# Hybrid decoder layer on 8 cores: top-k threshold searched in scores scaled by a power of two, with constant steps

## The chip, the cores and the metric

One Trainium2 chip, all 8 of its cores. Every core runs the same program on two of the sixteen sequences. The time is that of the slowest core, in microseconds (us). Each core has TensorE (PE, matmuls), VectorE (DVE), ScalarE (ACT), GpSimd (POOL) and SyncE (SP, which issues the DMAs); each engine works through its own instructions in order and waits on semaphores for the others.

## What is computed

One layer over x of 16 x 2048 x 1024, float32: a norm, one input projection, sparse attention and a Mamba-2 mixer side by side, an output projection, then an MLP with squared relu. The change lies in the choice of keys for the attention. Each query keeps the 256 causal keys with the highest index score:

```python
dots = jnp.einsum("bthd,bsd->bths", qib, k_idx_f) * (IDX_DIM ** -0.5)
score = jnp.einsum("bth,bths->bts", wb, jax.nn.relu(dots))
causal = key_pos[None, :] <= q_pos[:, None]
score = jnp.where(causal[None], score, -jnp.inf)
_, idx = lax.top_k(score, n_sel)
k_sel = jax.vmap(lambda kb, ib: kb[ib])(k, idx)
```

## The kernel before

A tile is 128 queries, a pair is two neighbouring tiles (a = 0 and 1). A core has two sequences of 16 tiles, so 16 pairs: p = 0 to 7 are the first sequence, 8 to 15 the second. The score row of tile i of a sequence has (i + 1) x 128 columns, so pair 1 has rows of 384 and 512 columns, pair 7 rows of 1920 and 2048. The kernel doesn't sort. It searches, for each query, a threshold that 256 scores reach, by 26 halvings (N_BIS), and then adds -30000 to the logits of all keys below it. Pairs 0 and 8 have at most 256 keys and need no search (`chosen(p)` is false).

The stages that matter here:

- I, the index scores. TensorE multiplies the index queries and keys (L654) into PSUM in units of up to 512 columns and two heads; ScalarE takes their relu into one of two buffers `rr` (L1002); VectorE multiplies by the head's weight and adds up in `S2` (L1272). ScalarE writes a buffer only when VectorE has finished with the unit two before, and TensorE writes its banks only when ScalarE has read them. After a tile's last unit VectorE takes the row's largest absolute value (L1279) and adds the causal mask to the last 128 columns (L1282).
- T, the search, all on VectorE: the power of two under the maximum (L1289), a table of its 32 halvings for each tile (L1294), and the first `thp` (L1298). A step counts, for each tile, the scores that reach the threshold (L1305, with an accumulator), takes the step's width where the count is high enough (L1308, into `uw`), adds it to the lowered threshold (L1312, into `thr`) and lowers that for the step after (L1314, into `thp`). At the end the mask is written (L1326, `negm`), on which the attention of this pair waits (L676).
- AT is the attention, A the input projection, S and X the Mamba mixer, O the output projection, U and D the MLP (L843 up, L855 down); F and O2 end a pair. GpSimd squares the MLP's relu (L1482) and does the mixer's elementwise work (L1417 to L1454).

One list, `order`, written out at build time, is walked by every engine. For most p it weaves the score stage of pair p with the MLP's up projection of pair p - 2 and half of the mixer of pair p - 1; then comes the search T(p) on VectorE, while TensorE does the attention of pair p - 1, the down projection, the mixer and the input projection of pair p + 1; then the scores of pair p + 1 begin. VectorE does nothing but I and T in this part. After the last pair the attention follows its search with nothing between.

All waits on an engine go through a small class that leaves out a wait for a value already waited for.

## Time and profile before

| | |
|---|---|
| median of 3 runs | 2875.57 us (2871.61 to 2889.02) |
| the profiled execution | 2877.31 us |
| its slowest core (core 5) | span 2875.8 us |
| spans of the 8 cores | 2847.7 to 2875.8 us |
| PE busy | 2234.0 us, 78% |
| DVE busy | 1906.7 us, 66% |
| ACT busy | 1547.9 us, 54% |
| POOL busy | 1144.4 us, 40% |
| mean granted TensorE clock, core 5 | 0.896 |

All rows are of core 5. A group row reads: line, engine, operation, output and input shapes, number of instructions | busy us in all, mean ns of one | idle us of the engine before them and what ended it. A windows row reads: the stretch and its length, busy us (and instructions) of PE, PE's weight load, DVE, ACT and POOL, the granted clock, the DMA share, GB/s. A waits row reads: who waited for whom: us in all, times, the longest. A row in order of time reads: start, us (both in us), engine, line, operation, shapes, how many were merged, and in brackets the idle time before it and what ended it. The time that a row gives a small instruction includes what it stood blocked after its start.

### The profile page before, as it was taken

What the parts mean: (1) busy time and instruction counts of PE and PEld (TensorE: products, weight loads), DVE (VectorE), ACT (ScalarE), POOL (GpSimd) and SP (SyncE); (2) the same over time, 40 slices, a digit from 0 to 9 for tenths busy, and PEclk for the clock granted to TensorE, in tenths of its full rate; (3) what the DMA queues carried; (4) which work ended last, traced back from release to release, by engine and by line L of the source; (5) the groups of instructions that cost most, each with busy time, mean ns of one, the idle gap of its engine ahead of it and who ended that gap; (6) DMA issues with size and microseconds to landing.
All of it is one profiled execution on the core that took longest, in us unless ns stands there. A gap on an engine that the chain in (4) does not pass through costs nothing.

```text
span 2875.8 us, 46660 instructions; the slowest of 8 cores (2847.7 to 2875.8 us)
## 1 busy us (share of the span) xinstructions
PE 2234.0 (78%) x14629; PEld 1365.0 (47%) x14629; DVE 1906.7 (66%) x3147; ACT 1547.9 (54%) x2771; POOL 1144.4 (40%) x916
## 2 busy tenths in 40 slices
PE   1552788989798896887979797979898787782967
PEld 0331545555554635436346555556464635431525
DVE  1128276878989999998005466787989999998000
ACT  3233556565565565564655656555566566552641
POOL 1015344536363523614236363636362433621523
PEclk9875998989898898998989899989899898995978
DMA  9989975555554535435345656555464544421446
GB/s 279 284 260 197 202 220 186 194 181 183 183 176 155 183 126 176 132 134 182 132 161 183 214 186 203 180 202 176 169 191 152 175 136 166 140 98 59 154 139 212
DMA packets 159634, 507.61 MB, mean 177 GB/s; under 512 B 15521, under 2 KB 45217, under 8 KB 156322
## 3 DMA queue, kind: packets, MB, share of 16 engines
q1 hardware_dynamic: 148354, 489.42, 52.7%
q0 software_dynamic: 11040, 15.21, 3.5%
q8 instruction: 124, 2.03, 0.3%
q14 instruction: 116, 0.95, 0.1%
HBM read 480.45 MB, written 42.99 MB: 182 GB/s over the span
## 4 chain that ended last, share of the span: by engine, by line
DVE 34%; PE 34%; ACT 11%; issue 9%; DMA 7%; POOL 3%; SPq 1%; DVEq 1%; ACTq 0%; POOLq 0%
DVE arena L1305 21%; PE be L855 7%; PE be L843 7%; DVE arena L1272 6%; PE be L568 5%; DMA arena<-wblk 3%; PE be L821 3%; DMA arena<-x 3%; PE al L679 2%; DVE arena L1314 2%; DVE arena L1312 2%; PE al L695 2%; DVE arena L1308 2%; PE al L676 1%; PE be L631 1%
## 5 line engine op out<-in xcount | busy, mean ns | idle before, releaser
L1305 DVE TENSOR_SCALAR_CACHE_REDUCE arena<-arena 128x384 int8<-128x384 f32 (+6 forms) x728 | 1045.4, 1473 | 0.8 <-issue 0.8
L1272 DVE SCALAR_TENSOR_TENSOR arena<-arena 128x512 f32<-128x512 f32 (+3 forms) x320 | 360.8, 1136 | 364.8 <-ACT arena L1002 341.5
L843 PE MATMUL be<-arena 128*128 128x256 bf16 x4096 | 509.4, 284 | 15.9 <-ACT arena L1162 9.8
L855 PE MATMUL be<-arena 128*128 128x512 bf16 x2048 | 500.4, 384 | 6.2 <-DMA arena<-wblk 6.2
L1482 POOL TENSOR_TENSOR arena<-arena 128x512 bf16<-128x512 f32 x256 | 306.8, 1204 | 434.2 <-ACT arena L1162 433.2
L1015 ACT ACTIVATE arena<-al 128x1024 bf16<-128x1024 f32 x272 | 278.1, 1022 | 346.1 <-PE al L679 217.6
L843 PEld LDWEIGHTS be<-arena 128*128 128x128 bf16 x4096 | 406.2, 102 | 102.2 <-issue 39.4
L568 PE MATMUL be<-arena 128*128 128x256 bf16 x2048 | 278.7, 305 | 106.6 <-ACT arena L1135 89.4
L855 PEld LDWEIGHTS be<-arena 128*128 128x128 bf16 x2048 | 201.4, 99 | 246.3 <-issue 21.2
L568 PEld LDWEIGHTS be<-arena 128*128 128x128 bf16 x2048 | 221.2, 109 | 165.8 <-issue 115.9
L1162 ACT ACTIVATE arena<-be 128x512 f32<-128x512 f32 x256 | 152.6, 597 | 191.9 <-PE be L843 174.8
L1465 POOL TENSOR_TENSOR arena<-arena 128x512 bf16<-128x512 f32 x32 | 40.6, 1268 | 396.8 <-ACT arena L1024 396.8
L1002 ACT ACTIVATE arena<-al 128x1024 f32<-128x1024 f32 (+3 forms) x160 | 143.5, 898 | 98.7 <-DVE arena L1272 98.2
L676 PE MATMUL al<-arena 64*128 64x512 bf16 x544 | 107.8, 388 | 111.8 <-ACT arena L1015 68.8
L1312 DVE TENSOR_TENSOR arena<-arena 128x2 f32<-128x2 f32 x364 | 127.9, 351 | 65.0 <-DVE arena L1308 65.0
L679 PE MATMUL al<-arena 128*128 128x512 bf16 x544 | 168.7, 393 | 0.0
L695 PE MATMUL al<-arena 128*128 128x512 bf16 x544 | 166.4, 388 | 0.9 <-ACT arena L1015 0.6
L1314 DVE TENSOR_TENSOR arena<-arena 128x2 f32<-128x2 f32 x364 | 130.1, 357 | 39.9 <-DVE arena L1312 2.4
L1308 DVE SCALAR_TENSOR_TENSOR arena<-arena 128x2 f32<-128x2 f32 x364 | 122.5, 337 | 39.6 <-DVE arena L1305 1.8
L821 PE MATMUL be<-arena 128*128 128x512 bf16 x512 | 131.6, 422 | 6.1 <-ACT arena L1110 5.9
L676 PEld LDWEIGHTS al<-arena 64*128 64x128 bf16 x544 | 29.8, 93 | 223.5 <-issue 223.4
L1473 POOL TENSOR_TENSOR arena<-arena 128x1024 f32<-128x1024 f32 x32 | 75.1, 2348 | 145.5 <-ACT arena L1135 145.5
(183 smaller groups left out, 3179.9 us busy)
## 6 DMA issues: line engine op xcount, KB each, us to landing
arena<-wblk SPq DMA_DIRECT2D x752, 512.0 KB, 4.5
arena<-x SPq DMA_DIRECT2D x64, 512.0 KB, 4.9
arena<-w_up SPq DMA_DIRECT2D x16, 1024.0 KB, 12.2
out<-arena SPq DMA_DIRECT2D x32, 512.0 KB, 3.0
arena<-w_in SPq DMA_DIRECT2D x8, 1408.0 KB, 15.4
wblk<-arena SPq DMA_DIRECT2D x16, 512.0 KB, 12.2
wblk<-w_down POOLq DMA_DIRECT2D x16, 512.0 KB, 50.9
wblk<-arena POOLq DMA_DIRECT2D x8, 704.0 KB, 13.6
```

Of the source, the lines that this page charges most:

```text
L568: mm = e.matmul(out=bb(bank)[:, col:col + 256], lhsT=wv[:, kc, c0:c0 + 128], rhs=uT[:, kc, :], start=(kc == 0), stop=(kc == 7))
L679: mm = e.matmul(out=ab(g), lhsT=negm[:, a, j * 128:(j + 1) * 128], rhs=I4, start=False, stop=(i - j > 1))
L695: mm = e.matmul(out=ab(2 + g), lhsT=v1[:, tile_at(j - 1), 64 * g:64 * g + 128], rhs=E_sb[n % 2][:, g, :], start=(j == 1), stop=(j == i + 1))
L821: mm = e.matmul(out=bb(2 * a + nh), lhsT=mixT[:, 4 * cg + c4, a * 128:(a + 1) * 128], rhs=w[:, c4, :], start=(cg == 0 and c4 == 0), stop=( ...
L843: mm = e.matmul(out=bb(k % 2)[:, f * 256:(f + 1) * 256], lhsT=wv[:, kc, f * 128:(f + 1) * 128], rhs=hnT[:, kc, :], start=(kc == 0), stop=( ...
L855: mm = e.matmul(out=bb(2 * a + nh), lhsT=aT[:, 4 * fg + f4, a * 128:(a + 1) * 128], rhs=w[:, f4, :], start=(fg == 0 and f4 == 0), stop=(fg ...
L1015: e.activation(out=flat(E_sb[n % 2]), in_=ab(0, 2), func=AF.Exp, scale=0.125).then_inc(a_E, 1)
L1272: e.scalar_tensor_tensor(out=Sc, in0=rr[n % 2][:, half, 0:wd], scalar=wI[p % 2][:, a, h:h + 1], in1=pert[:, c:c + wd] if h == 0 else Sc, o ...
L1305: e.tensor_scalar(out=junk8[:, a, 0:n], in0=S2[:, a, 0:n], scalar1=thr[:, a:a + 1], scalar2=None, op0=ALU.is_ge, op1=ALU.add, accum_out=cn ...
L1312: e.tensor_tensor(out=thr, in0=uw, in1=thp, op=ALU.add).then_inc(v_th, 1)
L1314: e.tensor_tensor(out=thp, in0=thr, in1=wtab[:, :, k + 2], op=ALU.subtract).then_inc(v_thp, 1)
L1482: e.tensor_tensor(out=aT[:, 2 * k:2 * k + 2, :].rearrange("p a b -> p (a b)"), in0=r32[k % 2], in1=r32[k % 2], op=ALU.mult).then_inc(o_aT, 1)
```

## The change

The scores are scaled once, so that the steps of the search are the same constants for every query. In the score stage, after the maximum of a tile, VectorE now takes its power of two (one column), forms from it with integer arithmetic the power of two that brings the maximum to between a half and one, and multiplies the row by it: one pass over all but the last 128 columns, and one instruction that scales these and adds the mask. The table `wtab`, `thp` and the semaphores v_w and v_thp go. A step of the search is two counts, a compare and multiply with immediates (`uw`) and one instruction that adds -w and `uw` to the threshold; the next count waits for it.

```diff
--- before.py
+++ after.py
@@ -241,8 +241,8 @@
     ss2, sd2, r2 = sm(2), sm(2), sm(2)
     ss3, sd3, r3 = sm(2), sm(2), sm(2)
     maxS, M2 = sm(2), sm(2)
-    wtab = sm(64).rearrange("p (a b) -> p a b", a=2)
-    thr, thp, cnt, uw, tha, thf = sm(2), sm(2), sm(2), sm(2), sm(2), sm(2)
+    scl = sm(2)
+    thr, cnt, uw, tha, thf = sm(2), sm(2), sm(2), sm(2), sm(2)
     misc = sm(8)
 
     ring = [take(BF16, [128, 2048]) for _ in range(N_RING)]
@@ -397,9 +397,9 @@
         sem("a_kiT"))
     p_xbc, a_xbc, o_halo = sem("p_xbc"), sem("a_xbc"), sem("o_halo")
     p_v, a_v, p_z, a_z = sem("p_v"), sem("a_v"), sem("p_z"), sem("a_z")
-    p_idx, a_relu, v_S, v_max, v_T, v_w, v_cnt, v_uw, v_th, v_thp, v_tf, v_negm = (
-        sem("p_idx"), sem("a_relu"), sem("v_S"), sem("v_max"), sem("v_T"), sem("v_w"), sem("v_cnt"), sem("v_uw"),
-        sem("v_th"), sem("v_thp"), sem("v_tf"), sem("v_negm"))
+    p_idx, a_relu, v_S, v_max, v_T, v_cnt, v_uw, v_th, v_tf, v_negm = (
+        sem("p_idx"), sem("a_relu"), sem("v_S"), sem("v_max"), sem("v_T"), sem("v_cnt"), sem("v_uw"),
+        sem("v_th"), sem("v_tf"), sem("v_negm"))
     p_qk, a_E, p_pv, a_lnS, a_rec, a_osb, o_mixA = (
         sem("p_qk"), sem("a_E"), sem("p_pv"), sem("a_lnS"), sem("a_rec"), sem("a_osb"), sem("o_mixA"))
     o_dtin, a_dt, o_a, p_cs, a_cst, a_ex, o_dte, o_negcs, a_dte, o_ddt = (
@@ -1273,48 +1273,51 @@
                                        in1=pert[:, c:c + wd] if h == 0 else Sc, op0=ALU.mult,
                                        op1=ALU.add).then_inc(v_S, 1)
             if kk == len(units(i)) - 1:
-                Sd = S2[:, a, nn - 128:nn]
+                Sd, tri = S2[:, a, nn - 128:nn], consts[:, CO_NEGTRI:CO_NEGTRI + 128]
                 dve.wait_ge(v_S, 2 * IU[u + 1])
-                if chosen(p):
-                    e.tensor_reduce(out=maxS[:, a:a + 1], in_=S2[:, a, 0:nn], axis=AX.X, op=ALU.max,
+                if not chosen(p):
+                    e.tensor_tensor(out=Sd, in0=Sd, in1=tri, op=ALU.add).then_inc(v_T, 1)
+                else:
+                    q = 2 * (p - p // NPS - 1) + a
+                    m, m2, sc = maxS[:, a:a + 1], M2[:, a:a + 1], scl[:, a:a + 1]
+                    e.tensor_reduce(out=m, in_=S2[:, a, 0:nn], axis=AX.X, op=ALU.max,
                                     apply_absolute_value=True).then_inc(v_max, 1)
-                    dve.wait_ge(v_max, 3 * (p - p // NPS - 1) + a + 1)
-                e.tensor_tensor(out=Sd, in0=Sd, in1=consts[:, CO_NEGTRI:CO_NEGTRI + 128], op=ALU.add).then_inc(v_T, 1)
+                    dve.wait_ge(v_max, 3 * q + 1)
+                    e.tensor_scalar(out=m2.bitcast(I32), in0=m.bitcast(I32), scalar1=0x7F800000, scalar2=None,
+                                    op0=ALU.bitwise_and).then_inc(v_max, 1)
+                    dve.wait_ge(v_max, 3 * q + 2)
+                    e.tensor_scalar(out=sc.bitcast(I32), in0=m2.bitcast(I32), scalar1=-1, scalar2=0x7E800000,
+                                    op0=ALU.mult, op1=ALU.add).then_inc(v_max, 1)
+                    dve.wait_ge(v_max, 3 * q + 3)
+                    e.tensor_scalar(out=S2[:, a, 0:nn - 128], in0=S2[:, a, 0:nn - 128], scalar1=sc, scalar2=None,
+                                    op0=ALU.mult)
+                    e.scalar_tensor_tensor(out=Sd, in0=Sd, scalar=sc, in1=tri, op0=ALU.mult,
+                                           op1=ALU.add).then_inc(v_T, 1)
 
         def stage_T(p):
             i0 = 2 * p % nt
             if chosen(p):
                 q = p - p // NPS - 1
-                dve.wait_ge(v_max, 3 * q + 2)
-                e.tensor_scalar(out=M2.bitcast(I32), in0=maxS.bitcast(I32), scalar1=0x7F800000, scalar2=None,
-                                op0=ALU.bitwise_and).then_inc(v_max, 1)
                 e.memset(thr, 0.0).then_inc(v_th, 1)
-                dve.wait_ge(v_max, 3 * q + 3)
-                for a in range(2):
-                    e.tensor_scalar(out=wtab[:, a, :], in0=consts[:, CO_POW:CO_POW + 32], scalar1=M2[:, a:a + 1],
-                                    scalar2=2.0, op0=ALU.mult, op1=ALU.mult).then_inc(v_w, 1)
-                dve.wait_ge(v_w, 2 * (q + 1))
-                dve.wait_ge(v_th, q * (N_BIS + 1) + 1)
-                e.tensor_tensor(out=thp, in0=thr, in1=wtab[:, :, 1], op=ALU.subtract).then_inc(v_thp, 1)
                 dve.wait_ge(v_T, 2 * (p + 1))
                 for k in range(N_BIS):
-                    t = q * N_BIS + k
+                    t, w = q * N_BIS + k, 2.0 ** -(k + 1)
                     dve.wait_ge(v_th, t + q + 1)
                     for a in range(2):
                         n = (i0 + a + 1) * 128
                         e.tensor_scalar(out=junk8[:, a, 0:n], in0=S2[:, a, 0:n], scalar1=thr[:, a:a + 1], scalar2=None,
                                         op0=ALU.is_ge, op1=ALU.add, accum_out=cnt[:, a:a + 1]).then_inc(v_cnt, 1)
                     dve.wait_ge(v_cnt, 2 * (t + 1))
-                    e.scalar_tensor_tensor(out=uw, in0=cnt, scalar=float(topk) - 0.5, in1=wtab[:, :, k], op0=ALU.is_ge,
-                                           op1=ALU.mult).then_inc(v_uw, 1)
+                    e.tensor_scalar(out=uw, in0=cnt, scalar1=float(topk) - 0.5, scalar2=2 * w, op0=ALU.is_ge,
+                                    op1=ALU.mult).then_inc(v_uw, 1)
                     dve.wait_ge(v_uw, t + 1)
-                    dve.wait_ge(v_thp, t + q + 1)
-                    e.tensor_tensor(out=thr, in0=uw, in1=thp, op=ALU.add).then_inc(v_th, 1)
-                    dve.wait_ge(v_th, t + q + 2)
-                    e.tensor_tensor(out=thp, in0=thr, in1=wtab[:, :, k + 2], op=ALU.subtract).then_inc(v_thp, 1)
+                    e.scalar_tensor_tensor(out=thr, in0=thr, scalar=-w, in1=uw, op0=ALU.add,
+                                           op1=ALU.add).then_inc(v_th, 1)
+                dve.wait_ge(v_th, (q + 1) * (N_BIS + 1))
                 e.scalar_tensor_tensor(out=tha, in0=thr, scalar=-1.0, in1=thr, op0=ALU.mult,
                                        op1=ALU.max).then_inc(v_tf, 1)
-                e.tensor_tensor(out=thf, in0=thr, in1=wtab[:, :, N_BIS], op=ALU.subtract).then_inc(v_tf, 1)
+                e.tensor_scalar(out=thf, in0=thr, scalar1=2.0 ** -N_BIS, scalar2=None,
+                                op0=ALU.subtract).then_inc(v_tf, 1)
                 dve.wait_ge(v_tf, 3 * q + 2)
                 e.scalar_tensor_tensor(out=thf, in0=tha, scalar=-2.4e-7, in1=thf, op0=ALU.mult,
                                        op1=ALU.add).then_inc(v_tf, 1)
```

## Rows read from the trace of the kernel before

**Rows 1.** The page's part 4: the chain's share of the span, by engine.

```profile
DVE 34%; PE 34%; ACT 11%; issue 9%; DMA 7%; POOL 3%; SPq 1%; DVEq 1%; ACTq 0%; POOLq 0%
```

**Rows 2.** Groups by line: three small instructions of VectorE, score matmuls of TensorE.

```profile
L1312 DVE TENSOR_TENSOR arena<-arena 128x2 f32<-128x2 f32 x364 | 127.9, 351 | 65.0 <-DVE arena L1308 65.0
...
L1314 DVE TENSOR_TENSOR arena<-arena 128x2 f32<-128x2 f32 x364 | 130.1, 357 | 39.9 <-DVE arena L1312 2.4
L1308 DVE SCALAR_TENSOR_TENSOR arena<-arena 128x2 f32<-128x2 f32 x364 | 122.5, 337 | 39.6 <-DVE arena L1305 1.8
...
L654 PE MATMUL al<-arena 64*128 64x512 bf16 (+3 forms) x320 | 58.6, 363 | 43.4 <-ACT arena L1002 43.4
```

**Rows 3.** Windows: pair 2, then pair 7, with each engine's busy time.

```profile
343.00:491.00 148.00, 120.88 (x849) 78.28 (x848) 99.93 (x212) 82.63 (x162) 67.42 (x55) 0.95 0.69 208
1153.00:1354.00 201.00, 168.76 (x1086) 100.39 (x1086) 187.02 (x229) 114.81 (x196) 83.84 (x65) 0.91 0.47 154
```

**Rows 4.** TensorE's waits: 966 to 1153, 1153 to 1354, 1354 to 1515 us.

```profile
PE al L654 <- ACT arena L1002: 6.6, 2, 4.1
...
PE al L654 <- ACT arena L1002: 16.3, 2, 13.9
...
PE be L843 <- ACT arena L1162: 5.3, 1, 5.3
```

**Rows 5.** TensorE's waits: 2277 to 2460 us, then 2460 to 2657 us.

```profile
PE al L654 <- ACT arena L1002: 6.5, 3, 4.1
...
PE al L676 <- DVE arena L1326: 40.8, 1, 40.8
...
PE al L654 <- ACT arena L1002: 12.7, 2, 8.9
```

**Rows 6.** VectorE in order of time, two search steps of pair 6.

```profile
1133.79 0.16 DVE L1308 SCALAR_TENSOR_TENSOR arena<-arena 128x2 f32<-128x2 f32 x1
1134.12 0.16 DVE L1312 TENSOR_TENSOR arena<-arena 128x2 f32<-128x2 f32 x1 [0.17 <-DVE arena L1308]
1134.39 0.16 DVE L1314 TENSOR_TENSOR arena<-arena 128x2 f32<-128x2 f32 x1
1134.47 1.94 DVE L1305 TENSOR_SCALAR_CACHE_REDUCE arena<-arena 128x1664 int8<-128x1664 f32 x1
...
1138.52 1.03 DVE L1308 SCALAR_TENSOR_TENSOR arena<-arena 128x2 f32<-128x2 f32 x1
1139.72 1.05 DVE L1312 TENSOR_TENSOR arena<-arena 128x2 f32<-128x2 f32 x1 [0.17 <-DVE arena L1308]
```

**Rows 7.** GpSimd in order of time, the same stretch.

```profile
1138.49 1.04 POOL L1482 TENSOR_TENSOR arena<-arena 128x512 bf16<-128x512 f32 x1 [1.14 <-ACT arena L1162]
1139.49 1.26 POOL L1423 TENSOR_TENSOR arena<-arena 128x512 bf16<-128x512 f32 x1
```

**Rows 8.** ScalarE in order of time, end of pair 7's search.

```profile
1355.00 0.60 ACT L1002 ACTIVATE arena<-al 128x512 f32<-128x512 f32 x1 [6.84 <-DVE arena L1272]
```

**Rows 9.** VectorE at the start of the searches of pairs 5, 6, 7.

```profile
835.54 0.29 DVE L1282 TENSOR_TENSOR arena<-arena 128x128 f32<-128x128 f32 x1
...
839.36 1.67 DVE L1305 TENSOR_SCALAR_CACHE_REDUCE arena<-arena 128x1408 int8<-128x1408 f32 x1
...
1010.04 1.24 DVE L1289 TENSOR_SCALAR arena<-arena 128x2 int32<-128x2 int32 x1
...
1199.09 1.27 DVE L1282 TENSOR_TENSOR arena<-arena 128x128 f32<-128x128 f32 x1
...
1201.23 2.21 DVE L1305 TENSOR_SCALAR_CACHE_REDUCE arena<-arena 128x1920 int8<-128x1920 f32 x1
```

**Rows 10.** GpSimd at the start of pair 6's search.

```profile
1009.95 1.29 POOL L1423 TENSOR_TENSOR arena<-arena 128x512 bf16<-128x512 f32 x1 [3.22 <-ACT arena L1076]
```

**Rows 11.** VectorE's groups with shapes kept apart: one-tensor passes.

```profile
L1326 DVE TENSOR_SCALAR arena<-arena 128x1920 bf16<-128x1920 f32 x2 | 2.4, 1220 | 0.4 <-DVE arena L1319 0.4
...
L1223 DVE TENSOR_SCALAR arena<-arena 32x128 f32<-32x128 f32 x8 | 1.6, 268 | 0.0
```

## The prediction

> **What bounds the kernel now.** I began with the chain of work that ended last [rows 1]: VectorE and TensorE carry it with 34% each, so neither bounds the whole run. The groups of the page come next [rows 2]. The count over the scores (L1305) is VectorE's main work. Behind it stand three instructions on two columns, 364 of each: L1308, L1312 and L1314. Their means are 337 to 357 ns, where an undisturbed one takes 160 [rows 6]: 380 us of VectorE together. The question is where VectorE's time is the kernel's time.
>
> Two stretches answer that [rows 3]. A pair of tiles early in a sequence (pair 2) takes 148 us with VectorE busy for 100. Pair 7 takes 201 us with VectorE busy for 187. The score rows grow by 256 columns a pair, so VectorE takes over late in each sequence. How much of it TensorE feels is in its waits [rows 4, 5]. It waits for the relu copies (L1002), which wait for score buffers that VectorE frees after its search: 4.1 and 2.5 us in the stretch that begins with the scores of pair 6, 13.9 and 2.4 for pair 7, and 5.3 for pair 8 (named L1162, but ScalarE's queue stood for 6.8 us behind the relu L1002 [rows 8]). The second sequence has the same at pair 14 (6.5), at pair 15 (12.7, the longest 8.9), and at its end 40.8 us with nothing else to run. All of TensorE's idle time ahead of its score matmuls (L654) is 43.4 us [rows 2], and 42.1 of it are these, so in the pairs before 6 and 14 time saved on VectorE is worth next to nothing. **These waits, not VectorE's busy share, limit what the change can pay.**
>
> **The search step.** In an undisturbed step [rows 6] L1308 starts at 1133.79, L1312 at 1134.12, L1314 at 1134.39 and the next count at 1134.47: 0.68 us from L1308 to the count. From L1308 to L1312 are 0.33 us with two waits (v_uw, v_thp), from L1312 to L1314 0.27 with one, and the count follows L1314 by 0.08 with none. The change drops L1314 and the wait on v_thp, but puts the wait for v_th ahead of the count. So the new step is 0.27 + 0.27 = 0.54: it saves 0.14 to 0.15 us, 3.8 in 26 steps. Behind the new wait on VectorE stands only the count, which needs the value anyway. The bounds: nothing, if the count, which reads its threshold through a pointer, restarts slower than L1314 did; 0.34, if the wait cost nothing. I take the row with the same wait.
>
> The Trainium skill (VectorE: DVE Perf Modes, "The DRAIN you can't avoid" and "Rules for kernel authors") says that semaphores between chained instructions cost nothing extra and that only the number of instructions counts. By it the step would save one whole instruction of 0.16 us, 4.2 in a search and not 3.8; the two waits of 0.33 against the one of 0.27 in the rows speak against it.
>
> **The port.** The other part of the means is blocking. L1308 at 1138.52 lasts 1.03 us and ends with GpSimd's multiply of 1138.49; L1312 then lasts 1.05 us and ends with the next one of 1139.49 [rows 6, 7]. Over all steps L1314 loses 357 - 161 = 196 ns on average [rows 2], 5.1 us in 26 steps. With it gone nobody loses that: the count, 1.94 us on 1664 columns behind each step, keeps its rate beside GpSimd. The ends are 0, if the block only moves to the next small instruction, and 5.1. I take all of it, because the next small one stands behind two counts of 1 to 2 us each, by when a multiply of 1.0 to 1.3 us is over. L1308 becomes a one-tensor instruction with immediates. It could stop contending, but L1289, also one tensor of 128x2, lasted 1.24 us at 1010.04 and ended with GpSimd's at 1009.95 + 1.29 [rows 9, 10]. So it blocks as before: 0, with 4.6 us a search (L1308's 176 ns x 26) as the other end.
>
> **The start of a search.** From the end of L1282 to the first count are 3.5 us in pair 5 (835.83 to 839.36) and 0.9 in pair 7 (1200.36 to 1201.23) [rows 9]; the exponent, two table rows and the first thp are in it, blocked in pair 5. What stays is one memset and one wait, about 0.25 us by the spacings in the search [rows 6]. Saved: 3.3 in pair 5, 0.6 in pair 7; pair 6 lies between, 1.9. A search thus saves 3.8 + 5.1 + this: 12.2, 10.8 and 9.5 us in pairs 5, 6 and 7.
>
> **What is added,** inside the score stage of each tile: after the maximum, two instructions on one column with a wait each, at 0.27 us [rows 6], so 0.54 a tile; and the pass that scales the tile. It is one-tensor float32. L1326 on 1920 columns takes 1.22 us, and L1223 on 128 columns 0.27 [rows 11]: some 0.20 fixed, less 0.08 overlap, and 1920 columns per us. Both tiles of pair 5 have 1280 + 1408 = 2688 columns to scale, pair 6 3200, pair 7 3712: 1.6, 1.9 and 2.2 us. The masked addition of L1282 becomes a multiply and add over the same 128 columns, no change. Blocks of the passes by GpSimd: nothing to 1.3 us a pass; the passes of L1326 in the row met none, L1289 met one, and I take 0.5 a pair. A pair pays 3.2, 3.5 and 3.8 us. In the early pairs this lies in VectorE's idle time [rows 3], at nothing; its full price there, if that cover is gone, is 2.2 us in pair 1 (1.1 for the chain, 640 columns, 0.5 of blocks) to 3.0 in pair 4 (2176 columns), some 20 over the eight early pairs. The other end for the pass is the rate of the counts, 1664 columns in 1.94 us [rows 6], which would double the 5.0 us that the columns of pairs 5 to 7 take, +10 over both sequences. The semaphores that go are worth nothing by themselves: no engine but VectorE waited on them, and no DMA moves. After the last step the subtraction of L1317 gets an immediate in place of a table column, for a like instruction on the same two columns.
>
> **The sum, sequence one** (gains against the profiled run). Pair 5's search ends 12.2 us less some 2.2 of its additions earlier (the rest falls in gaps): 10. TensorE's 4.1 and 2.5 us at pair 6 are then gone, and it is the one behind: only 6.6 arrive. The last tile's chain (1.9) is exposed, 4.7 remain; the search adds 10.8: 15.5. At pair 7 TensorE now comes 6.6 earlier, VectorE 15.5: of 13.9 us of wait 5.0 remain, so VectorE still binds and 15.5 arrive. VectorE pays 3.8 and saves 9.5: 21.2. TensorE, 15.5 less 1.8 for the first tile's chain ahead, can take another 5.3 at pair 8: **19**. **Sequence two:** 6.5 arrive at pair 14, 4.6 remain, the search makes it 15.4. The wait of 8.9 plus those 6.5 is just used up. Then -3.8 and +9.5 make 21.1, and 40.8 us of wait stand at its end: **21**. Together 40. The profiled run lasted 2877.3 us (span 2875.8), 1.7 over the median of 2875.6. 2877.3 - 40 is 2837; I forecast **2836**, 1.4% down.
>
> **Rivals.**
> *A: TensorE becomes the bound sooner, or the blocks move.* If half of L1314's blocking moves to its neighbours and the step saves 2 us instead of 3.8, each search loses 4.4, and the same sum gives 11 + 12: **2853**. For it: GpSimd's multiplies come end to end, so that L1312 was blocked right behind L1308 [rows 6, 7]. Against: the long counts between.
> *B: the multiply with immediates, or the small instructions altogether, stop contending.* Another 4.6 a search, which by the same sum brings 4.6 more in each sequence: **2827**. For: one input less. Against: L1289's row.
> The Trainium skill (SBUF: State Buffer, "Who interferes with whom") has a one-input instruction contend only in a two-port mode; here a 128x2 one did wait [rows 9, 10].
> *C: contention is conserved.* GpSimd holds the port as long as before; each hold is met by someone, and the new long passes meet it where GpSimd is densest, under the squares. Then the 5.1 of blocking stays, each tile pays 1.3 for its pass, and the chain ahead of the next tile's relus reaches TensorE also in early pairs. A late search saves 3.8 + 1.9, its stage pays 5.7: nothing gained, and the eight early pairs, a third of whose price I let through, pay 1.5 each: **2888**, slower. It decides from the point where a pair's additions exceed about 6 us.
> *D: little arrives,* because the count restarts slower behind its own wait (0.25 us a step more than I count, which eats the 3.8 and half of the 5.1): each search is worth 6.4 less, 5 or 6 arrive in each sequence, **2866**.
>
> **How the numbers follow.** The forecast holds 0.62, A 0.20, B 0.06, C 0.04, D 0.08. From 2818 (B with everything undisturbed) to 2862 (A, plus the doubled passes) leaves out D, C and a little of each. A change under 1%, 29 us, can hardly be told from none here. All of B, nine tenths of the forecast and a fifth of A lie below 2847: faster 0.66. C splits between same and slower: slower 0.03, same 0.31.
>
> **What would show it.** A search step of two counts and two small instructions, 0.54 us from the first small one to the next count; the two small ones still near 340 ns on average; 28 passes of 0.3 to 1.2 us in place of the tables; no wait of TensorE at pair 6 and some 5 us at pair 7; L1002's wait at pair 8 gone; the 40 us at the end shorter by no more than what VectorE gained against TensorE. I am wrong if a step is not shorter by 0.14 when undisturbed, if the passes run at the rate of the counts, or if TensorE's early pairs grow.

## The result and the profile after

| | before | after |
|---|---|---|
| median of 16 runs | 2888.16 us | 2868.88 us |
| profiled execution | 2877.31 us | 2868.61 us |
| ratio, 95% interval | | 0.9914 [0.9885, 0.9944] |
| mean span of the cores in the profile | 2866.1 us | 2845.2 us |

The change makes the kernel faster by 0.9%, some 25 us; the forecast was 1.4%, 40 us. In some executions of either kernel, and of those below, one die runs at a lower clock for longer; ratios leave these out, medians don't, so the ratio is the number to compare.

The slowest core of the profiled execution is core 6 at a clock of 0.874. The chain's share by engine, to be held against [rows 1], is given for that core first and then for core 5, the core of [rows 1], at nearly its old clock (0.900, before 0.896):

```profile
PE 48%; DVE 18%; ACT 14%; issue 9%; DMA 7%; POOL 2%; SPq 2%; ACTq 0%; DVEq 0%; POOLq 0%
```

```profile
PE 39%; DVE 28%; ACT 13%; issue 10%; DMA 6%; POOL 2%; SPq 0%; DVEq 0%; ACTq 0%; POOLq 0%
```

On core 5 VectorE fell from 34% of the chain to 28% and TensorE rose from 34% to 39%: the change did take work off the path, and the path moved. The larger shift on core 6 (18% and 48%) can't be put down to the change, since that core's TensorE also had the lower clock. (The chain changes from core to core, so it gives a direction and no size.)

Everything from here is core 5 again, where the span went from 2875.8 to 2834.7 us. In the new code the count is L1308, `uw` L1311, `thr` L1314; the maximum L1283, the exponent L1286 and L1289, the scaling pass L1292, the multiply with mask L1294; the end of a search is L1317, L1319, L1322 and the mask L1329. GpSimd's square is L1485. First VectorE in order of time: the end of a tile of pair 6, then of the second tile with the start of the search, then one undisturbed step.

```profile
969.66 1.89 DVE L1283 TENSOR_REDUCE arena<-arena 128x1 f32<-128x1664 f32 x1
971.65 0.15 DVE L1286 TENSOR_SCALAR arena<-arena 128x1 int32<-128x1 int32 x1
971.91 0.15 DVE L1289 TENSOR_SCALAR arena<-arena 128x1 int32<-128x1 int32 x1
972.17 1.02 DVE L1292 TENSOR_SCALAR arena<-arena 128x1536 f32<-128x1536 f32 x1
973.11 1.35 DVE L1294 SCALAR_TENSOR_TENSOR arena<-arena 128x128 f32<-128x128 f32 x1
...
996.93 1.75 DVE L1292 TENSOR_SCALAR arena<-arena 128x1664 f32<-128x1664 f32 x1
998.60 0.34 DVE L1294 SCALAR_TENSOR_TENSOR arena<-arena 128x128 f32<-128x128 f32 x1
998.89 0.06 DVE L1301 MEMSET arena<- 128x2 f32 x1
999.13 1.95 DVE L1308 TENSOR_SCALAR_CACHE_REDUCE arena<-arena 128x1664 int8<-128x1664 f32 x1 [0.18 <-DVE arena L1301]
...
1009.82 1.95 DVE L1308 TENSOR_SCALAR_CACHE_REDUCE arena<-arena 128x1664 int8<-128x1664 f32 x1
...
1013.88 0.17 DVE L1311 TENSOR_SCALAR arena<-arena 128x2 f32<-128x2 f32 x1
1014.16 0.16 DVE L1314 SCALAR_TENSOR_TENSOR arena<-arena 128x2 f32<-128x2 f32 x1
1014.44 1.95 DVE L1308 TENSOR_SCALAR_CACHE_REDUCE arena<-arena 128x1664 int8<-128x1664 f32 x1
```

And GpSimd beside the two tile ends:

```profile
972.30 2.01 POOL L1443 TENSOR_TENSOR arena<-arena 128x512 f32<-128x512 f32 x1
...
996.53 1.27 POOL L1426 TENSOR_TENSOR arena<-arena 128x512 bf16<-128x512 f32 x1 [3.22 <-ACT arena L1076]
```

An undisturbed step takes 0.56 us from L1311 to the count (1013.88 to 1014.44), where it was 0.68 [rows 6]; with its counts it takes 4.62 us (from 1009.82). The two integer instructions on one column are never disturbed. The pass is: in the first tile it runs free (1.02 us for 1536 columns), GpSimd's L1443 stretches to 2.01 us beside it (its shortest is 1.26), and then the multiply with mask, 0.34 us when nothing holds it, ends only at 974.46, just after GpSimd's end at 974.31. In the second tile the pass itself stands until GpSimd's 996.53 + 1.27 = 997.80 and lasts 1.75 us, while the multiply behind it takes only 0.34. Whichever of the two comes second pays. The groups say how often; this is VectorE before:

```profile
L1282 DVE TENSOR_TENSOR arena<-arena 128x128 f32<-128x128 f32 x32 | 14.9, 465 | 3.7 <-DVE arena L1279 0.5
...
L1319 DVE SCALAR_TENSOR_TENSOR arena<-arena 128x2 f32<-128x2 f32 x14 | 2.3, 161 | 1.5
...
L1315 DVE SCALAR_TENSOR_TENSOR arena<-arena 128x2 f32<-128x2 f32 x14 | 2.2, 154 | 0.0
...
L1326 DVE TENSOR_SCALAR arena<-arena 128x640 bf16<-128x640 f32 x2 | 1.5, 738 | 0.7 <-DVE arena L1319 0.7
```

and after:

```profile
L1311 DVE TENSOR_SCALAR arena<-arena 128x2 f32<-128x2 f32 x364 | 129.7, 356 | 39.9 <-DVE arena L1308 1.4
L1314 DVE SCALAR_TENSOR_TENSOR arena<-arena 128x2 f32<-128x2 f32 x364 | 106.4, 292 | 40.4 <-DVE arena L1311 3.2
...
L1294 DVE SCALAR_TENSOR_TENSOR arena<-arena 128x128 f32<-128x128 f32 x28 | 29.6, 1059 | 0.0
...
L1322 DVE SCALAR_TENSOR_TENSOR arena<-arena 128x2 f32<-128x2 f32 x14 | 7.7, 549 | 1.5
L1317 DVE SCALAR_TENSOR_TENSOR arena<-arena 128x2 f32<-128x2 f32 x14 | 6.3, 447 | 1.8 <-DVE arena L1314 0.6
...
L1329 DVE TENSOR_SCALAR arena<-arena 128x640 bf16<-128x640 f32 x2 | 5.4, 2710 | 0.4 <-DVE arena L1322 0.4
...
L1292 DVE TENSOR_SCALAR arena<-arena 128x256 f32<-128x256 f32 (+13 forms) x28 | 32.1, 1148 | 3.0
```

The masked addition of 465 ns became a multiply of 1059: 28 times 0.6 us, 17 us. The 28 passes take 32.1 us; at the prediction's rate (30,464 columns at 1920 per us, 0.2 fixed) they would take 21.5. Of the last instructions of a search, L1317 and L1322 were L1315 and L1319 before. They stood undisturbed in this profile (154 and 161 ns) and now take 447 and 549: the search ends earlier and its end lies beside other work of GpSimd. The first mask pass of pairs 2 and 10 (640 columns) grew from 0.74 to 2.71 us.

Now TensorE. Its score matmuls that waited for ScalarE's relu, one by one in order of time, in the score stages of pairs 6 and 7; the kernel before first:

```profile
968.89 0.61 PE L654 MATMUL al<-arena 64*128 64x512 bf16 x2 [4.12 <-ACT arena L1002]
...
991.50 0.61 PE L654 MATMUL al<-arena 64*128 64x512 bf16 x2 [2.51 <-ACT arena L1002]
...
1156.02 0.61 PE L654 MATMUL al<-arena 64*128 64x512 bf16 x2 [13.85 <-ACT arena L1002]
...
1179.70 0.39 PE L654 MATMUL al<-arena 64*128 64x512 bf16 x2 [2.44 <-ACT arena L1002]
```

```profile
978.06 0.61 PE L654 MATMUL al<-arena 64*128 64x512 bf16 x2 [4.28 <-ACT arena L1002]
...
1133.16 0.61 PE L654 MATMUL al<-arena 64*128 64x512 bf16 x2 [4.60 <-ACT arena L1002]
...
1158.31 0.61 PE L654 MATMUL al<-arena 64*128 64x512 bf16 x2 [5.32 <-ACT arena L1002]
```

These are two kinds. The one at a stage's start is VectorE's lateness from the search: 4.12 is gone, 13.85 became 4.60. The one in the middle comes when VectorE works through the end of the first tile before it frees a buffer: **2.51 became 4.28, and 2.44 became 5.32.** There the additions stand on TensorE's own path, though not alone: without them the two are 3.31 and 3.08 (e1_raw below), so at pair 6 some 0.8 of the rise of 1.8 is TensorE coming earlier. In the second sequence the middle ones went from 1.95 to 4.04 (pair 14) and from 3.84 to 4.48 (pair 15). What remains later in the waits of the whole stretch: at pair 8, and at the end ([rows 4, 5] had 5.3 and 40.8):

```profile
PE be L843 <- ACT arena L1162: 3.5, 1, 3.5
...
PE al L676 <- DVE arena L1329: 36.8, 1, 36.8
```

And VectorE now waits for TensorE, ahead of the scores of pair 6 and, summed over that score stage, for 7.2 us, where it never waited for ScalarE's relu before:

```profile
947.41 1.62 DVE L1272 SCALAR_TENSOR_TENSOR arena<-arena 128x512 f32<-128x512 f32 x2 [3.38 <-ACT arena L1002]
```

```profile
DVE arena L1272 <- ACT arena L1002: 7.2, 3, 3.4
```

**Where the time went, pair by pair.** From the starts and ends in the trace I worked out three stretches of each late pair: from the first score product (L1272) to the first count; from there to the end of the mask; and the gap to the next pair's first product. Means over the 8 cores, in us; before and after over two profiles each (those of experiments e5 and e6 with them).

| pair | before | after | e1_raw | e2_thp | e4_20steps | e8_pipe |
|---|---|---|---|---|---|---|
| 5 | 44.2 / 126.6 / 0 | 48.2 / 114.8 / 2.3 | 43.1 / 119.1 / 1.6 | 46.0 / 126.1 / 0 | 48.2 / 94.0 / 22.6 | 45.8 / 110.7 / 6.7 |
| 6 | 46.1 / 139.4 / 0 | 51.4 / 131.3 / 0.1 | 47.6 / 133.2 / 0 | 48.4 / 137.9 / 0 | 51.7 / 102.6 / 18.8 | 50.3 / 125.3 / 0 |
| 7 | 48.1 / 153.4 / 0 | 51.6 / 147.5 / 0 | 47.8 / 149.6 / 0 | 51.7 / 152.6 / 0 | 55.3 / 111.9 / 13.8 | 50.8 / 141.8 / 0 |
| 13 | 45.1 / 126.8 / 0 | 48.3 / 114.8 / 1.6 | 43.1 / 119.8 / 1.1 | 46.7 / 127.9 / 0 | 48.2 / 94.0 / 22.3 | 45.8 / 110.7 / 5.6 |
| 14 | 45.3 / 137.9 / 0 | 51.7 / 131.2 / 0 | 46.9 / 130.5 / 0 | 48.9 / 138.1 / 0 | 52.3 / 102.6 / 19.4 | 50.9 / 125.0 / 1.2 |
| 15 | 48.1 / 149.7 | 51.2 / 144.4 | 49.7 / 145.0 | 51.7 / 148.1 | 55.3 / 112.8 | 51.5 / 139.0 |

The searches are shorter by 11.8, 8.1, 5.9, 12.0, 6.7 and 5.3 us, 8.3 on average. The score stages are longer by 4.0, 5.3, 3.5, 3.2, 6.4 and 3.1. The pairs' full lengths, from one pair's first product to the next and again as means over the cores and two profiles, show the rest: pair 4 is shorter by 4.1 us and pair 12 by 2.9, pairs 2, 3, 10 and 11 together by 3.2, pairs 8 and 9 are longer by 3.0 together, and **pair 1 is longer, 143.2 us after 136.1**. Only pair 1 of the early ones stands clear of the scatter of the cores (2.5 us before and 4.2 after, as a standard deviation).

### The profile page after: what moved, and what is told of

Read it like the earlier page. It is cut to its first block, busy times and chain, and to the rows that moved or that the text cites. A ratio compares the mean times of both kernels' runs of the same rounds, so it can differ in the third digit from the quotient of the medians.

```text
span 2867.0 us, 45883 instructions; the slowest of 8 cores (2833.1 to 2867.0 us)
## 1 busy us (share of the span) xinstructions
PE 2275.0 (79%) x14524; PEld 1382.0 (48%) x14629; DVE 1849.7 (65%) x2811; ACT 1545.9 (54%) x2771; POOL 1153.2 (40%) x916
## 4 chain that ended last, share of the span: by engine, by line
PE 48%; DVE 18%; ACT 14%; issue 9%; DMA 7%; POOL 2%; SPq 2%; ACTq 0%; DVEq 0%; POOLq 0%
PE be L855 11%; DVE arena L1308 8%; PE be L843 7%; PE be L568 7%; DVE arena L1272 7%; PE be L821 4%; PE al L679 4%; PE al L695 3%; DMA arena<-x 3%; PE al L676 2%; DMA arena<-wblk 2%; PE be L631 2%; PE be L762 1%; ACT arena L1135 1%; ACT arena L1126 1%
## 5 line engine op out<-in xcount | busy, mean ns | idle before, releaser
L1308 DVE TENSOR_SCALAR_CACHE_REDUCE arena<-arena 128x384 int8<-128x384 f32 (+6 forms) x728 | 1048.2, 1477 | 48.6 <-DVE arena L1314 3.2
L1272 DVE SCALAR_TENSOR_TENSOR arena<-arena 128x512 f32<-128x512 f32 (+3 forms) x320 | 362.3, 1142 | 427.2 <-ACT arena L1002 404.5
L843 PE MATMUL be<-arena 128*128 128x256 bf16 x4096 | 516.2, 286 | 12.9 <-ACT arena L1162 9.7
L1485 POOL TENSOR_TENSOR arena<-arena 128x512 bf16<-128x512 f32 x256 | 308.3, 1211 | 395.0 <-ACT arena L1162 393.7
L568 PE MATMUL be<-arena 128*128 128x256 bf16 x2048 | 280.5, 306 | 107.6 <-ACT arena L1135 89.4
L1311 DVE TENSOR_SCALAR arena<-arena 128x2 f32<-128x2 f32 x364 | 136.1, 374 | 39.9 <-DVE arena L1308 1.4
L1314 DVE SCALAR_TENSOR_TENSOR arena<-arena 128x2 f32<-128x2 f32 x364 | 110.0, 302 | 40.4 <-DVE arena L1311 3.2
## 6 DMA issues: line engine op xcount, KB each, us to landing
arena<-w_up SPq DMA_DIRECT2D x16, 1024.0 KB, 11.9
wblk<-w_down POOLq DMA_DIRECT2D x16, 512.0 KB, 48.9
```

The source lines that it names most:

```text
L568: mm = e.matmul(out=bb(bank)[:, col:col + 256], lhsT=wv[:, kc, c0:c0 + 128], rhs=uT[:, kc, :], start=(kc == 0), stop=(kc == 7))
L843: mm = e.matmul(out=bb(k % 2)[:, f * 256:(f + 1) * 256], lhsT=wv[:, kc, f * 128:(f + 1) * 128], rhs=hnT[:, kc, :], start=(kc == 0), stop=( ...
L1272: e.scalar_tensor_tensor(out=Sc, in0=rr[n % 2][:, half, 0:wd], scalar=wI[p % 2][:, a, h:h + 1], in1=pert[:, c:c + wd] if h == 0 else Sc, o ...
L1308: e.tensor_scalar(out=junk8[:, a, 0:n], in0=S2[:, a, 0:n], scalar1=thr[:, a:a + 1], scalar2=None, op0=ALU.is_ge, op1=ALU.add, accum_out=cn ...
L1485: e.tensor_tensor(out=aT[:, 2 * k:2 * k + 2, :].rearrange("p a b -> p (a b)"), in0=r32[k % 2], in1=r32[k % 2], op=ALU.mult).then_inc(o_aT, 1)
```

## The experiments

Theory M: the added work in the score stage costs more than counted, through GpSimd. Theory H: VectorE gets its time back, but TensorE has taken over by then. Where the expectations name others, they say what these are. The edits are against the kernel after, except where said.

**e1_raw: the additions taken out.** No exponent, no pass; the mask is added as before. The search then runs on unscaled scores, its thresholds mean nothing, and the last threshold is moved so far down that every causal key is kept: this kernel leaves the choice of keys out and is there for its time alone.

```diff
-                    dve.wait_ge(v_max, 3 * q + 1)
-                    e.tensor_scalar(out=m2.bitcast(I32), ...
-                    e.tensor_scalar(out=sc.bitcast(I32), ...
-                    e.tensor_scalar(out=S2[:, a, 0:nn - 128], ...
-                    e.scalar_tensor_tensor(out=Sd, in0=Sd, scalar=sc, in1=tri, ...
+                    dve.wait_ge(v_max, q + 1)
+                    e.tensor_tensor(out=Sd, in0=Sd, in1=tri, op=ALU.add).then_inc(v_T, 1)
```

> The changed kernel without its additions in the score stage: no exponent, no scaling pass, the mask added as in the kernel before; the search on unscaled scores, so its thresholds mean nothing, and the mask threshold is moved far down so that every causal key is kept. Theory M (the additions cost more than forecast, because the instruction behind the pass meets GpSimd): the undisturbed cores end 8 to 14 us earlier than in the changed kernel (which has about 2842 us, 25 under the kernel before), ratio to the kernel before about 0.987. Theory H (TensorE's headroom is used up, the additions fall into gaps): 0 to 3 us, ratio 0.990 to 0.991.

Ratio to before 0.9853 [0.9813, 0.9893], against 0.9914 for the whole change: the mean span of the cores over the runs is 2829.6 us, after 2845.4. So the additions cost 16 us at the end, a little more than the 8 to 14 expected; the two ratios' intervals just overlap. In the table they lengthen the six late score stages by 5.1, 3.8, 3.8, 5.2, 4.8 and 1.5 us, 4.0 on average; pair 1 takes 137.3 us. TensorE's waits in the middle of the stages fall to 3.31 (pair 6) and 3.08 us (pair 7) on core 5, from 4.28 and 5.32: the additions stood there. The stage of pair 6 still takes 47.6 us without them, where 46.1 less the old start of the search (1.9) is 44.2: the other 3.4 us I put down to TensorE's pace. Both theories have a part.

**e2_thp: the third small instruction put back,** with its wait, from a constant table; all else as after.

```diff
+                e.tensor_tensor(out=thp, in0=thr, in1=cw[:, :, 1], op=ALU.subtract).then_inc(v_thp, 1)
...
-                    e.scalar_tensor_tensor(out=thr, in0=thr, scalar=-w, in1=uw, ...
+                    dve.wait_ge(v_thp, t + q + 1)
+                    e.tensor_tensor(out=thr, in0=uw, in1=thp, op=ALU.add).then_inc(v_th, 1)
+                    dve.wait_ge(v_th, t + q + 2)
+                    e.tensor_tensor(out=thp, in0=thr, in1=cw[:, :, k + 2], op=ALU.subtract).then_inc(v_thp, 1)
```

> The changed kernel with the third small instruction of each step put back as a two-tensor subtraction, and the wait ahead of it (the count follows it without a wait); everything else as changed. If the forecast's step is right, a late search gets 8 to 9 us longer again (0.1 us a step undisturbed, 0.2 us of blocking), and with the additions still there the kernel loses all of its gain: ratio 0.997 to 1.004. Theory H: the kernel loses only what TensorE could use, about half, ratio 0.995. If the blocking had only moved to the neighbours in the changed kernel, the search gets 3 us longer, ratio 0.994.

Ratio 1.0054 [1.0029, 1.0079]: slower than the kernel before, and just above the 0.997 to 1.004 expected. The mean span is 2885.1 us, 40 above the kernel after. The six late searches are longer than after's by 11.3, 6.6, 5.1, 13.1, 6.9 and 3.7, 7.8 on average. So the shorter step alone is worth the 40 us that were forecast for the whole, and what was added takes some 16 of them back: this kernel, with the additions and the old step, has a mean span 17 us above the kernel before (2868.5 in the same rounds).

**e3_narrow: the two small instructions split into four of one column,** the threshold as a pointer scalar instead of a second tensor.

```diff
+                    for a in range(2):
+                        e.tensor_scalar(out=uw[:, a:a + 1], in0=cnt[:, a:a + 1], scalar1=float(topk) - 0.5,
+                                        scalar2=2 * w, op0=ALU.is_ge, op1=ALU.mult).then_inc(v_uw, 1)
+                    dve.wait_ge(v_uw, 2 * (t + 1))
+                    for a in range(2):
+                        e.tensor_scalar(out=thr[:, a:a + 1], in0=uw[:, a:a + 1], scalar1=thr[:, a:a + 1],
+                                        scalar2=-w, op0=ALU.add, op1=ALU.add).then_inc(v_th, 1)
```

> The changed kernel with its two small instructions of a step on two columns split into four on one column, none of which has two tensors (the threshold goes in as a pointer scalar). If a one-column instruction doesn't contend with GpSimd, the four last 0.15 us each, none is blocked, and a step is 0.35 us of blocking less and some 0.2 us of extra instructions: a late search 3 to 5 us shorter, undisturbed cores 4 to 10 us earlier, ratio 0.988 to 0.990. If they contend as well, the search is 5 us longer, ratio 0.996.

```profile
L1316 DVE TENSOR_SCALAR arena<-arena 128x1 f32<-128x1 f32 x728 | 121.9, 209 | 40.4 <-DVE arena L1312 1.5 <-issue 0.4
L1312 DVE TENSOR_SCALAR arena<-arena 128x1 f32<-128x1 f32 x728 | 78.6, 149 | 40.8 <-DVE arena L1308 1.4 <-issue 1.0
```

On one column nothing is blocked any more: 149 and 209 ns are the undisturbed lengths, where two columns took 356 and 292 on average. The Trainium skill says why: a one-input instruction contends only in a two-port mode (SBUF: State Buffer, "Who interferes with whom"), and that mode splits the access pattern along its outermost dimension of more than one element, which has to be even, or odd and equal for input and output (VectorE: DVE Perf Modes, "Mode 2×_2P — use both read ports for one tensor"). One column can't be split, two can; the rows agree. Yet the ratio is 0.9887 [0.9841, 0.9932], not separable from after's: four instructions cost about what two blocked ones did. The late searches are at most 2 us shorter, where 3 to 5 were expected.

**e4_20steps: 20 halvings in place of 26,** with coarser thresholds: `N_BIS = 20`.

> The changed kernel with 20 steps instead of 26: the thresholds are coarser. Each late search is 26, 29 and 33 us shorter. If VectorE is the limit from pair 5 on, most of it arrives: 120 us or more, ratio 0.95. Theory H: TensorE can use only its remaining waits on VectorE, about 10 us in the first sequence and 10 plus the last search's 33 in the second: 45 to 55 us, ratio 0.973 to 0.976.

Ratio 0.9722 [0.9673, 0.9771]. The six late searches are 166 us shorter than after's, the mean span (2794.2) only 51. VectorE's first product of pair 6:

```profile
967.84 1.62 DVE L1272 SCALAR_TENSOR_TENSOR arena<-arena 128x512 f32<-128x512 f32 x2 [23.30 <-ACT arena L1002]
```

It stands 23 us for ScalarE's relu, that is for TensorE, and gaps of 14 to 23 us follow every late search (table). Pair 5 takes 164.8 us here and 165.4 in the kernel after: **the search no longer sets its length, and the change had already reached that floor.** The floor is not TensorE's work alone: pair 5 takes 163.9 us in e1_raw and 162.6 in e10_oneport, so the additions in their present form hold it up by 1.5 to 3 us. Pairs 6 and 7 fall to 173.1 and 181.0 (after 182.8 and 198.9), so there VectorE still had 10 and 18 us to give. What a faster search can bring is in the last two pairs of each sequence. Theory H stands for pairs 4 and 5 and for 12 and 13. And TensorE's middle waits are still 4.28 and 5.31 us at pairs 6 and 7, though VectorE is early: no faster search removes them.

**e5_before and e6_after: both kernels once more,** for a second profile of each on one chip.

> The kernel before, unchanged, profiled once more. From the scores of pair 1 to those of pair 2 the first profile had 135.5 us as the mean of the cores, the changed kernel and its variants 137 to 143. If the additions cost time there (the scaling passes beside the early DMAs), this profile shows 134 to 137 again; if that stretch merely scatters with the early transfers, it shows 138 to 143.

> The changed kernel, profiled once more: 142 us from the scores of pair 1 to those of pair 2 if that is its own, 135 to 143 if it scatters. The instruction behind the scaling pass has a mean near 1060 ns again, against 465 for its predecessor in the kernel before.

2882.35 and 2871.01 us. Pair 1 takes 136.6 and 144.6 us (135.5 and 141.8 in the first two profiles): the 7 us are no accident of one execution. The multiply L1294 has a mean of 946 ns on core 5, the masked addition before it in the new profile 534, and the two last small instructions of a search take 11.2 us in all against 6.5, where the first profiles had 14.0 against 4.5.

**e7_swap: the multiply with mask ahead of the pass.**

```diff
-                    e.tensor_scalar(out=S2[:, a, 0:nn - 128], ...)
                     e.scalar_tensor_tensor(out=Sd, in0=Sd, scalar=sc, in1=tri, op0=ALU.mult,
-                                           op1=ALU.add).then_inc(v_T, 1)
+                                           op1=ALU.add)
+                    e.tensor_scalar(out=S2[:, a, 0:nn - 128], ...).then_inc(v_T, 1)
```

> The changed kernel with the two instructions of the scaling swapped: first the multiply and add over the last 128 columns, then the pass over the rest. Theory M, in the form that GpSimd, held up by the pass, takes the port at its end and the next two-tensor instruction waits for one of GpSimd's multiplies: the mean of the multiply and add falls from 1059 ns to under 600. In the second tile what follows the pass is a memset and the counts, which don't need the port, so the search starts 0.5 to 0.8 us earlier in each pair; in the first tile the block moves to the next score instruction. Cores 3 to 6 us earlier, ratio 0.989 to 0.991. Rival: the mean stays near 1000 because GpSimd is simply busy at that point, and nothing is gained.

Ratio 0.9903 [0.9881, 0.9924]. The multiply falls to 763 ns, but the passes grow (1.95 us for 1408 columns on core 5), and from the end of the maximum to the next product or count the 28 tiles lose 80.9 us instead of 86.4. In time that can't be told from none. I had expected under 600 ns, or near 1000 if nothing changed; it lies between.

**e10_oneport: the pass in the form with an accumulator,** which nothing reads; the values are the same.

```diff
-                                    op0=ALU.mult)
+                                    op0=ALU.mult, op1=ALU.add, accum_out=misc[:, 4:5])
```

> The changed kernel with the scaling pass in the form that also accumulates (its sum is not used), which runs at the rate of the counts: 1.6 to 2.2 us a tile in late pairs instead of 0.9 to 1.2 undisturbed. If it is the port that makes the additions dear, the pass is never blocked, GpSimd isn't held up, and the multiply and add behind it falls from about 1000 ns to 300 to 600: the chain of a late pair stays where it is or gets up to 1 us longer, ratio 0.990 to 0.993. If the port has no part in it, the passes' full extra length of 2 us a late pair is added, ratio 0.994 to 0.996.

```profile
L1294 DVE SCALAR_TENSOR_TENSOR arena<-arena 128x128 f32<-128x128 f32 x28 | 19.3, 688 | 0.0
...
L1292 DVE TENSOR_SCALAR_CACHE_REDUCE arena<-arena 128x1920 f32<-128x1920 f32 x2 | 4.4, 2213 | 0.2
...
L1292 DVE TENSOR_SCALAR_CACHE_REDUCE arena<-arena 128x1664 f32<-128x1664 f32 x2 | 3.9, 1946 | 0.2
```

The pass runs at the counts' rate, 1664 columns in 1.95 us, and is never blocked; the multiply behind it waits less (688 ns for 1059, where 300 to 600 were expected). Ratio 0.992 [0.9882, 0.9957], and 83.0 us from the maxima on, against 86.4. Half the speed costs nothing that the ratio shows: what made the fast pass dear was the port. The prediction's other end for the pass, "the rate of the counts", was nearly reached by blocking and not by rate: the six passes of pairs 5 to 7 take 11.3 us here, 9.6 in the kernel after, and 6.2 by the forecast's rate. And pair 1 takes 137.5 us, with the same additions: see e9_late.

**e9_late: no additions in pairs 1 to 3 and 9 to 11.** Those pairs keep all causal keys: their choice is left out.

```diff
+                    if p % NPS < 4:
+                        dve.wait_ge(v_max, 3 * q + 1)
+                        e.tensor_tensor(out=Sd, in0=Sd, in1=tri, op=ALU.add).then_inc(v_T, 1)
+                        e.memset(misc[:, 3:4], 0.0).then_inc(v_max, 2)
+                        return
```

> The changed kernel with its additions in the score stage left out in pairs 1 to 3 and 9 to 11 alone (a memset of one column keeps the semaphore's count; the thresholds of these pairs mean nothing, all their causal keys are kept). If the additions cost nothing in early pairs, as forecast, nothing moves: pair 1 to pair 2 stays at 142 to 145 us and the ratio at 0.991. If they cost the 7 us that the kernels with passes show there, pair 1 to 2 falls to 136 to 138 us, all else stays, and the ratio is 0.988 to 0.990.

Pair 1 takes 137.3 us again. So the additions of some 3 us cost 6 to 7 there, in a stretch where VectorE also scales the MLP's weights (L1245) and the DMA engines are busy all the time. The kernels whose pass is held by GpSimd have 141 to 145 us there (after, e2_thp, e3_narrow, e4_20steps, e7_swap), and e10_oneport, whose pass is not, has 137.5: as far as one profile tells, it goes with the fast form of the pass and not with the number of instructions. But the ratio is 0.9917 [0.9871, 0.9963], where 0.988 to 0.990 were expected: the 6 us don't come out at the end, or hide in the interval. Pair 13 took 174 us on two cores of this profile and 165 to 166 on the other six, so one pair of one core can scatter by more than that. How 3 us become 7, and where they go, stays open.

**e8_pipe: a version drawn from all this.** From the kernel *before*, with its table and unscaled scores: no `thp`, one-column instructions with pointer scalars, and the two tiles of a pair taken in turn, so that one's count runs while the other's threshold is due.

```diff
+                for k in range(N_BIS):
+                    count(k, 0)
+                    if k > 0:
+                        move(k - 1, 1)
+                    take(k, 0)
+                    count(k, 1)
+                    move(k, 0)
+                    take(k, 1)
+                move(N_BIS - 1, 1)
```

`take` is the compare times the table's entry k, `move` adds it to the threshold and subtracts entry k + 1.

> A version built from what the runs showed: the kernel before (unscaled scores, table of steps, no additions in the score stage) without thp, with one-column instructions that take the threshold and the step as pointer scalars, and with the two tiles' steps interleaved, so that the update of one tile stands behind the count of the other. If the additions and the port are what limits the changed kernel, it gains the 12 to 17 us of the kernel without additions plus some 5 us of blocking and waits a search, as far as TensorE allows: ratio 0.979 to 0.984. If the one-column instructions with two pointer scalars are slow (0.3 us each) or TensorE is already the limit, 0.985 to 0.988.

```profile
1030.27 0.27 DVE L1312 TENSOR_SCALAR arena<-arena 128x1 f32<-128x1 f32 x1
1030.46 0.21 DVE L1307 TENSOR_SCALAR arena<-arena 128x1 f32<-128x1 f32 x1
1030.66 1.95 DVE L1302 TENSOR_SCALAR_CACHE_REDUCE arena<-arena 128x1664 int8<-128x1664 f32 x1
...
1035.33 1.95 DVE L1302 TENSOR_SCALAR_CACHE_REDUCE arena<-arena 128x1664 int8<-128x1664 f32 x1
```

Ratio 0.9786 [0.9752, 0.9819], the best that computes the full result, and faster than both kernels. The rows are of core 0, pair 6. No instruction waits, and a step takes 4.67 us (1030.66 to 1035.33) whatever GpSimd does. The kernel after takes 4.62 undisturbed and 0.2 to 0.3 more for its blocks; e3_narrow, with the same four small instructions and the waits, takes 4.84. The late searches are 4 to 6 us shorter than after's. The score stages of pairs 5 to 7 are 0.8 to 2.4 us shorter too, though they hold the old start of the search again. What the turns are worth alone no run separates: this version also drops `thp`, has no additions and uses one-column instructions. e1_raw, with no additions and two blocked instructions a step, has a mean span of 2829.6 us, and this one 2820.3, so the turns and the one-column form together bring some 9 more, net of the old start of the search.

## Why the prediction was wrong, and where it was right

The direction and the mechanism of the gain held; the size didn't: 25 us for 40, and the median of 2868.9 us lies above the range. The ratio makes 2852.6 of the profiled 2877.3, inside the range and within a microsecond of rival A's 2853; that is luck, since A wanted a step that saves 2 us and half of the blocking moved. By its own steps:

**The search step held, though not in every search.** 0.56 us for 0.54, so 3.1 us in 26 steps, not 3.8. By the rule on semaphores weighed there (the Trainium skill, VectorE: DVE Perf Modes, "Rules for kernel authors") the step would have saved 0.16 us; it saved 0.12, so the trace disagrees and the waits do cost. The blocking of the third small instruction was gained in full: added up over a late search, the small instructions stood blocked for 14.2, 13.2 and 13.0 us before (pairs 5, 6, 7) and 14.3, 11.7 and 9.4 (13, 14, 15), and 5.5, 8.0, 7.8, 5.8, 6.9 and 7.1 after: 5.8 less on average, where I had 5.1. Not evenly: in pairs 5 and 13 the `thr` instruction lost its blocks too, in pair 15 `uw` took over 2.5 us. That is rival A's mechanism, in one pair of six. `uw` with immediates still blocks on two columns, as I took it from L1289, and B fell; e3_narrow shows what it would have needed. D fell: the count starts 0.28 us after L1314 (1014.16 to 1014.44). An average of 8.3 us a search (forecast 8.9) and the 40 us of e2_thp bear this part out. But the average is carried by pairs 5 and 13 (11.8 and 12.0). In pairs 6, 7, 14 and 15, on which the sum rests, it is 6.5.

**What is added was mis-sized.** This is the term that failed most plainly: the additions cost 16 us at the end (e1_raw), and the sum of the prediction, redone without them, gives 22.7 and 24.9 us in place of 19 and 21, so by this estimate it had priced them at some 8. I had 3.2 to 3.8 us a late pair; e1_raw gives 4.0 as a mean of the late score stages. From the end of the maximum to the next work, where nothing hides it, a pair loses 3.9 on average over all 14, and 6.2, 4.1, 4.9, 6.2, 5.1 and 5.8 in the late ones. Two integer instructions with waits and a rate of 1920 columns per us were right. Wrong were "blocks 0.5 a pair" and "no change" for the masked addition: the passes lost 10.6 us on core 5 and the multiply behind them 17, together 2 us a pair. I had priced the pass by rows that stood alone (L1326), and not the two-tensor instruction right behind it, which meets a GpSimd that the pass had kept waiting. That is rival C's mechanism; I gave it 0.04 and said that it decides from 6 us a pair, which pairs 5 and 13 reach.

**"At nothing in the early pairs" failed at pair 1**: 7 us there, as the mean of two profiles each. It is shown by e1_raw (137.3), e5_before, e6_after, e9_late and e10_oneport; its mechanism isn't. The score stage there is 1.4 us longer and the search 4.4 shorter; what grew, from 44 to 54 us, is the stretch from the end of the mask to the next pair's scores. In pairs 4 and 12, on the other hand, VectorE's search was just the limit (it went on to the next scores within 0.3 us), and 4.1 and 2.9 us came that I had written off.

**The end of a search** I passed over with "a like instruction". L1317 and L1322 cost 9.5 us more on core 5 over the run (14.0 against 4.5 for their like; in the second profiles 4.7 more). The instructions were alike; their moment wasn't. With the mask passes behind them, which GpSimd can hold too, the ends of the 14 searches are 13 us longer as a mean over the cores, 9.8 of it in pairs 2 and 10, where VectorE then waits anyway, and 4.4 in pairs 6, 7, 14 and 15. In pair 7 of core 5 it is 2.9:

```profile
1323.06 0.16 DVE L1317 SCALAR_TENSOR_TENSOR arena<-arena 128x2 f32<-128x2 f32 x1
1323.14 1.04 DVE L1319 TENSOR_SCALAR arena<-arena 128x2 f32<-128x2 f32 x1
1324.29 0.89 DVE L1322 SCALAR_TENSOR_TENSOR arena<-arena 128x2 f32<-128x2 f32 x1
1325.35 3.81 DVE L1329 TENSOR_SCALAR arena<-arena 128x1920 bf16<-128x1920 f32 x2 [0.18 <-DVE arena L1322]
```

with GpSimd's squares and mixer end to end beside it:

```profile
1323.12 1.04 POOL L1485 TENSOR_TENSOR arena<-arena 128x512 bf16<-128x512 f32 x1 [0.45 <-ACT arena L1162]
1324.12 1.04 POOL L1435 TENSOR_TENSOR arena<-arena 128x512 f32<-128x512 f32 x1
1325.12 1.04 POOL L1485 TENSOR_TENSOR arena<-arena 128x512 bf16<-128x512 f32 x1
1326.11 1.96 POOL L1440 TENSOR_TENSOR arena<-arena 128x512 f32<-128x512 f32 x1
```

**The sum.** How far ahead of the kernel before the new one is, counted from the start of pair 4 and of pair 12 (means, from the pairs' lengths and the table):

| | forecast | measured |
|---|---|---|
| start of pair 6 / 14 (VectorE) | 10 / 10 | 9.3 / 10.0 |
| its first count | 6.6 / 6.5 | 4.1 / 3.7 |
| start of pair 7 / 15 | 15.5 / 15.4 | 11.9 / 10.4 |
| start of pair 8 / end of the last search | 19 / 21.1 | 14.4 / 12.6 |

That TensorE would cut VectorE's lead at pair 6 was right. But I had both its waits there gone, "only 6.6 arrive", and took them for one kind. The 4.1 us were; the 2.5 are the end of the first tile, which the change makes longer, and rose to 4.3. That is 4.3 us off the forecast for TensorE at pair 6, and at pair 7 the same wait rose by 2.9 where I had 1.8. In a stage that TensorE paces these are lost to VectorE too: the stages of pairs 6 and 14 cost 4.7 us more than forecast. The searches of pairs 6, 7, 14 and 15 gave 8.1, 5.9, 6.7 and 5.3, not 8.9, which is 9.6 short: 4.4 in their longer ends, 2.8 in the shorter saving of a step, and the rest in blocks, nearly all of it in pair 15, where they fell by 2.3 and not 5.1. The lead never grew past 15, so the cap of 19 at pair 8 was never met. Of 40 us 27.0 came in the two late stretches. The early pairs take 6.6 back, most of it in pair 1; with 1 us gained ahead of the first scores that is the 21.4 us by which the mean spans of the two profiles each differ. The ratio's 25 us are of the slowest core in each run.

**The signs I named:** 0.54 us a step, shorter by 0.14: 0.56, shorter by 0.12. Small ones near 340 ns: 356 and 292. Passes of 0.3 to 1.2 us: up to 2.1. No wait of TensorE at pair 6: the first is gone, the middle one is 4.3. Some 5 us at pair 7: 4.6 at the start as forecast, and another 5.3 in the middle. The wait at pair 8 gone: no, 3.5 us remain. The end shorter: 36.8 for 40.8, within the bound given. "I am wrong if TensorE's early pairs grow": pair 1 did, by 7 us.

## What to carry over

Price an added instruction with a second tensor, or in a two-port mode, by who holds the port at that moment and by what stands right behind it, not by the mean of a like row elsewhere; a saving that shifts the schedule moves such meetings too, by several us a search. Where another engine waits, tell a wait for the late start of a stage from one inside it: only the first is paid back by a faster step elsewhere. Price a saving by what the very searches lose on which the sum rests, not by the mean of all. Shortening the loop, as in e4_20steps, shows in one run which waits and floors stay. And where a chain of tiny instructions waits for itself, try two chains in turn, and look first at what can be dropped without adding work elsewhere: e8_pipe, which did both, gave 2.1%, the new arithmetic 0.9%.

## What the runs showed of the hardware that I had not expected

- Small one-input instructions on one column (149 and 209 ns) are never held by GpSimd, on two columns they are (356 ns against 170 undisturbed).
- After a fast pass of VectorE the next two-tensor instruction waits for GpSimd: 1059 ns in the mean against 465 for the masked addition before (946 against 534 in the second profiles), and 688 behind a pass in the accumulating form. That form, at half the rate, costs the kernel no more (0.992 [0.9882, 0.9957] against 0.9914 [0.9885, 0.9944]).
- It goes both ways: GpSimd's L1443, 1.26 us at its shortest and 1.29 in the median, took 2.01 beside a pass.
